# Hybrid decoder layer on 8 cores: first two x tiles loaded and squared in halves, first rows ahead of a key rounding, value products reordered

### What is the reference?

```python
def rms_norm(x, g):
    y = x * lax.rsqrt(jnp.mean(x * x, axis=-1, keepdims=True) + NORM_EPS)
    return y * g
...
ada = c @ w_ada[l] + b_ada[l]                 # (1, 3 * 1024)
shift, scale, gate = jnp.split(ada, 3, axis=-1)
h = rms_norm(x, g_norm[l]) * (1.0 + scale) + shift
proj = h @ w_in[l]                            # q, k, v, gates of both branches
qa, ka, va, za, qb, kb, vb, fb, zb, ga, gb = split_cols(proj, IN_SPLITS)
# branch A: sliding window attention; branch B: forgetting attention over all keys
y_a = (att_a * silu(za)) @ w_o_swa[l]
y_b = (att_b * silu(zb)) @ w_o_fox[l]
merged = sigmoid(ga) * y_a + sigmoid(gb) * y_b
x = x + gate * (merged @ w_out[l])
return rms_norm(x, g_final)
```

### What was edited?

The loads of x tiles 0 and 1 are issued as two halves each (four blocks of D, 512 KB), and each half has a wait of its own, so that each of the two squares of a tile waits for its own half. ScalarE rounds the first key unit after it has written the high part of tile 0's block 0, where it did so before it. For the values of the first tile, the two products with the high weights of a block come first and no longer wait for the low weights; the two with the low weights follow them. The number of products and the bytes loaded stay the same.

```diff
--- before.py
+++ after.py
@@ -450,6 +450,7 @@
         ada_loaded = [[sem(f"ada_{what}_loaded{i}") for what in ("scale", "shift")] for i in range(ADA_SLOTS)]
         ada_used = sem("ada_used")
         x_loaded = [sem(f"x_loaded{i}") for i in range(2)]
+        x_front_loaded = [sem(f"x_front_half_loaded{i}") for i in range(2)]
         raw_loaded = [sem(f"raw_loaded{i}") for i in range(RAW)]
         out_unit_loaded = [sem(f"out_unit_loaded{i}") for i in range(len(OWN_RAW))]
         first_loaded = [sem(f"first_unit_loaded{i}") for i in range(len(first_units))]
@@ -734,6 +735,11 @@
                         sp.wait_ge(own_h_lo, KT)
                     elif n > 2:
                         sp.wait_ge(h_lo, (n - 2) * KT)
+                    if n < 2:
+                        front, back = tile_halves(n)
+                        sp.dma_start(xt[:, n, front], I["x_t"][n][:, front]).then_inc(x_front_loaded[n], 16)
+                        sp.dma_start(xt[:, n, back], I["x_t"][n][:, back]).then_inc(x_loaded[n], 16)
+                        return
                     sp.dma_start(xt[:, n % 2], I["x_t"][n]).then_inc(x_loaded[n % 2], 16)
 
                 def load_ada(a):
@@ -1086,11 +1092,12 @@
                 def first_values_hi(k):
 
                     pe.wait_ge(own_h_hi, k + 1)
+                    pe.wait_ge(unit_hi, hi_no[WV[k // 2]] + 1)
+                    for b in range(2):
+                        nc.tensor.matmul(ps[:, V_BANK + b, :], h_own[:, k, b * P:(b + 1) * P], wv_hi[:, k, 0:W], start=k == 0, stop=False)
                     wait_first_lo(pe, WV[k // 2], k % 2)
                     for b in range(2):
-                        rows = h_own[:, k, b * P:(b + 1) * P]
-                        nc.tensor.matmul(ps[:, V_BANK + b, :], rows, wv_hi[:, k, 0:W], start=k == 0, stop=False)
-                        nc.tensor.matmul(ps[:, V_BANK + b, :], rows, wv_lo[:, k, 0:W], start=False, stop=False)
+                        nc.tensor.matmul(ps[:, V_BANK + b, :], h_own[:, k, b * P:(b + 1) * P], wv_lo[:, k, 0:W], start=False, stop=False)
 
                 def first_values_lo(k):
 
@@ -1424,13 +1431,16 @@
                     nc.scalar.activation(unit_parts(u)[0], raw_of(u), ACT.Copy).then_inc(unit_hi, 1)
 
                 def squares_of(n):
-                    act.wait_ge(x_loaded[n % 2], 16 * (n // 2 + 1))
+                    if n >= 2:
+                        act.wait_ge(x_loaded[n % 2], 16 * (n // 2 + 1))
 
                     if n == 2:
                         act.wait_ge(stat_done, 1)
                     elif n > 2:
                         act.wait_ge(acc_done, n - 2)
-                    for part in tile_halves(n):
+                    for i, part in enumerate(tile_halves(n)):
+                        if n < 2:
+                            act.wait_ge((x_loaded if i else x_front_loaded)[n], 16)
                         nc.scalar.activation(squares_of_tile(n)[:, part, :], xt[:, n % 2, part, :], ACT.Square).then_inc(sq_done, 1)
 
                 def root(n):
@@ -1500,9 +1510,9 @@
                 act.wait_ge(bias_ready, 1)
                 gain_of(0)
                 hi_unit(WV[0])
-                hi_unit(WK[0])
                 shift_of(0)
                 first_h_of(0, 0)
+                hi_unit(WK[0])
                 first_h_of(1, 0)
                 for k in range(1, KT):
                     gain_of(k)
```

### What did one profiled run look like?

One profiled execution on the slowest core, in us unless ns is written; L12 is line 12 of the kernel. 1 busy time (PEld: TensorE's weight loads), 2 busy tenths in 40 slices (PEclk: granted clock), 3 DMA queues, 4 the chain that ended last, 5 costly groups with the idle time before them and its releaser, 6 DMA issues.

```text
span 473.5 us, 7862 instructions; the slowest of 8 cores (470.7 to 473.5 us)
## 1 busy us (share of the span) xinstructions
PE 441.9 (93%) x2830; PEld 386.0 (82%) x2834; DVE 323.1 (68%) x606; ACT 253.3 (53%) x467; POOL 168.2 (36%) x189
## 2 busy tenths in 40 slices
PE   3499899999999999999999999999999999999992
PEld 1399799999999999999877778877767677787882
DVE  2895639667676767645498546766678988846956
ACT  3586553342424242422764667677478777784522
POOL 3356422000000000020365835758445754357450
PEclk9999999999999999999999999999999999999997
DMA  7988493568857475423745343877965666829702
GB/s 205 330 314 304 147 315 80 153 180 244 276 156 235 118 240 160 107 74 82 251 152 184 135 142 130 243 229 243 304 231 185 230 216 230 302 82 269 270 1 89
DMA packets 48031, 92.77 MB, mean 196 GB/s; under 512 B 5285, under 2 KB 32357, under 8 KB 44646
## 3 DMA queue, kind: packets, MB, share of 16 engines
q1 hardware_dynamic: 47994, 92.27, 61.7%
HBM read 72.19 MB, written 20.07 MB: 195 GB/s over the span
## 4 chain that ended last, share of the span: by engine, by line
PE 62%; DVE 11%; ACT 8%; DMA 8%; issue 6%; POOL 4%; SPq 0%; DVEq 0%; ACTq 0%; POOLq 0%
PE ps L1013 11%; PE ps L1014 10%; PE ps L1015 10%; PE ps L1051 5%; PE ps L1052 5%; PE ps L1053 5%; DMA xt<-in_x_t 4%; DMA ada_b<-in_ada_t 4%; PE ps L1329 4%; PE ps L1311 3%; PE ps L1350 2%; PE ps L1312 2%; ACT wd_hi L1421 2%; PE ps L1354 2%; ACT p L1643 1%
## 5 line engine op out<-in xcount | busy, mean ns | idle before, releaser
L660 POOL TENSOR_TENSOR wd_lo<-raw,wd_hi 128x512 fp32r<-128x512 f32 (+1 forms) x39 | 56.1, 1440 | 198.1 <-ACT wd_hi L1421 181.1
L1013 PE MATMUL ps<-wd_hi,h_own 128*128 128x512 f32 (+1 forms) x144 | 56.4, 392 | 1.5 <-DVE wd_lo L660 1.1
L1015 PE MATMUL ps<-wd_hi,h_own 128*128 128x512 f32 (+1 forms) x144 | 54.9, 381 | 0.0
L1014 PE MATMUL ps<-wd_lo,h_own 128*128 128x512 f32 (+1 forms) x144 | 54.7, 380 | 0.0
L1421 ACT ACTIVATE wd_hi<-raw 128x512 fp32r<-128x512 f32 x64 | 38.7, 627 | 18.3 <-PE ps L1015 17.3
L660 DVE TENSOR_TENSOR wd_lo<-raw,wd_hi 128x512 fp32r<-128x512 f32 (+1 forms) x38 | 29.7, 783 | 22.4 <-ACT wd_hi L1421 15.6
L1473 ACT ACTIVATE k_hi<-ps 128x512 fp32r<-128x512 f32 x16 | 9.3, 596 | 56.7 <-PE ps L1053 56.7
L2016 DVE TENSOR_TENSOR h_own<-ps,h_own 128x512 fp32r<-128x512 f32 x48 | 32.9, 686 | 9.5 <-ACT h_own L1653 9.1
L1329 PEld LDWEIGHTS ps<-ident,p 128*128 128x128 f32 x224 | 26.4, 140 | 14.3 <-DVE h_own L2016 4.8
L1329 PE MATMUL ps<-ident,p 128*128 128x128 f32 x224 | 34.2, 275 | 3.7 <-ACT p L1643 3.1
L1653 ACT ACTIVATE h_own<-ps 128x512 fp32r<-128x512 f32 x48 | 28.7, 598 | 16.2 <-PE ps L1329 16.1
(11 more groups left out here) (311 smaller groups left out, 1366.8 us busy)
## 6 DMA issues: line engine op xcount, KB each, us to landing
raw<-in_w_units SPq DMA_DIRECT2D x52, 512.0 KB, 5.0
xt<-in_x_t SPq DMA_DIRECT2D x8, 1024.0 KB, 8.5
v_parts<-v_st SPq DMA_DIRECT2D x16, 512.0 KB, 4.8
kA<-k_parts SPq DMA_DIRECT2D x8, 1024.0 KB
v<-v_parts SPq DMA_DIRECT2D x8, 1024.0 KB, 5.8
ada_b<-in_ada_t SPq DMA_DIRECT2D x8, 512.0 KB, 17.0
k_parts<-k_hi SPq DMA_DIRECT2D x64, 64.0 KB, 2.5
k_parts<-k_lo SPq DMA_DIRECT2D x64, 64.0 KB, 2.4
```

The source lines that it names most:

```text
L660: engine.tensor_tensor(lo[:, cols], raw_of(u)[:, cols], f32(hi[:, cols]), ALU.subtract).then_inc(done, 1)
L1013: nc.tensor.matmul(o, hi, w_hi, start=begin, stop=False)
L1014: nc.tensor.matmul(o, hi, w_lo, start=False, stop=False)
L1015: return nc.tensor.matmul(o, lo, w_hi, start=False, stop=end)
```

### How fast was the old version?

| what | value |
|---|---|
| time, median of 3 runs | 476.17 us (476.04 to 478.25) |
| the profiled execution's own time | 475.26 us |
| its span, slowest core (core 6) | 473.5 us |
| spans of the eight cores | 470.7 to 473.5 us |
| TensorE (PE) busy | 441.9 us, 93% |
| VectorE (DVE) busy | 323.1 us, 68% |
| ScalarE (ACT) busy | 253.3 us, 53% |
| GpSimd (POOL) busy | 168.2 us, 36% |
| mean granted TensorE clock, core 6 | 0.994 |

### What did the forecast say?

TensorE was taken as the overall limit, with x tile 1's landing and row scales, then the loads, binding locally. Of at most 1.1 us gained, 0.4 us was taken to survive: 476.2 - 0.4 = 475.8 us, range 474.6 to 477.2 us.

### What happened to the run time?

The kernel needs nearly the same time, 0.39% more.

The changed kernel takes 478.77 us (median of 15 runs) beside 476.7 us of the kernel before on the same chip: ratio 1.0039, 95% interval 1.0028 to 1.005. It is slower by about 1.9 us, where a gain of 0.4 us was forecast. A second comparison on another chip gave 1.002 (1.0004 to 1.0036), so the two put the slowdown at 0.4% and 0.2%.

What follows compares the result with a forecast made beforehand.

Steps and rivals of the forecast that it cites:

- the load stream sets the time of this stage, not the start of TensorE: From about 28 us: a w_ada load lands at 47.3 us regardless, so TensorE starting 1.1 us sooner waits 2.3 us there.
- The bytes and their order stay as they are, so this landing stays: The w_ada load issued at 28.25 us was claimed still to land 19.04 us later, at 47.3 us.
- The early squares save 1.13 us until the row scales: Second x tile, landed at 12.1 us: front half squared and added while the back lands, saving 0.70 + 0.43 us.
- The key rounding takes about nothing from this path: Path to the first value product: moving the rounding costs about nothing, since the rows wait for the scaled x.
- the reordered value products wait for nothing: First tile's value products: claimed to wait for nothing at present; no separate size given.
- The strongest way to the slower side: Start of load stream: extra issues and smaller pieces land later w_ada tiles 2.5 us later, 478.7 us; slower by over 0.5%: 0.06.

### Why was the prediction wrong?

The forecast was 475.8 us, with 476.2 us before, a gain of 0.4 us that could be 1.1 us at most; the time measured was 478.77 us beside 476.7 us. Of the 3.0 us between forecast and measurement 0.5 us is the kernel before, whose median moved from 476.2 to 476.7 us, 0.4 us is the gain that didn't come, and some 2 us are the loss. The main cause is that the halved loads of the first two x tiles run slower than whole ones, so that every load behind them lands later. By point:

- **That the load stream sets the time of this stage, not the start of TensorE: right.** With whole x loads and only the key rounding and the value products moved, TensorE's first value product came 0.5 us earlier (20.8 against 21.3 us) and the time didn't move (0.9997, interval 0.9989 to 1.0005). A gain at the start is lost, as forecast, in the wait for the w_ada tiles (the weights from which VectorE makes the gain and the shift of each block) further on.
- **"The bytes and their order stay as they are, so this landing stays": this is the step that failed, and what it left out is the main cause of the slowdown.** The bytes and the order stayed, the rate didn't. With each of the first two x tiles loaded as two halves of 512 KB with rows of 4 KB, a core gets 126 to 141 GB/s in the first 6 us where whole tiles with rows of 8 KB give 186, and by 20 us it is 0.2 to 0.3 MB behind. From there the stream runs at the same 320 GB/s and more in either kernel, with the DMA engines busy for about 0.9 of the time and more, and doesn't make it up: the load that was to land at an unchanged time, that of w_ada tile 6, is read at 47.2 us in place of 45.6, as means of eight cores. The halves alone gave 1.0016 (1.0003 to 1.0029), the whole change 1.0039 and, on another chip, 1.002; the whole change with its x loads made whole again gave 0.9997. On average over the eight cores the halves alone and the whole change cost 0.9 us each (standard errors 0.1 and 0.2), and 0.9 us is what the 0.28 MB that the whole change is behind stand for at 323 GB/s.
- **The early squares save 1.13 us until the row scales: the arithmetic was right, its premise not.** It held the landing of the second x tile fixed at 12.1 us. The last half comes 1.55 us later than the whole tile did (12.95 against 11.40 us, mean of the cores), so that the row scales aren't earlier at all (18.3 us against 17.8; with the halves alone 17.8).
- **The key rounding takes about nothing from this path, and the reordered value products wait for nothing: both wrong, without effect on the time.** In the kernel before, ScalarE came to the shift and the first rows right behind that rounding on all eight cores, and on six of them TensorE's first value product was released by GpSimd's low weights (waits of 2.0 to 3.1 us); the rows that the forecast was read from are of core 6, where it was ScalarE. Moving the rounding and the value products, with whole x loads, put the first product 0.5 us earlier. It cost nothing and brought nothing at the end.
- **The strongest way to the slower side was named, the size was off.** It was that the two extra issues and the smaller pieces slow the start of the stream; the forecast gave it 2.5 us, a time of 478.7 us and a small chance. That this is close to the 478.77 us measured is luck, since the lag was smaller and the kernel before 0.5 us slower. The trace shows a lag of the loads of about 0.9 us at 20 us and 1.6 us at w_ada tile 6, and the time moved by 1 to 2 us. A lag between none and 2.5 us wasn't considered, and so the range ended at 477.2 us.

What comes on top of this lag in the time of the slowest core goes with the clock of single cores. The slowest core took about 1.9 us more in the first comparison and 1.0 us in the second, where the average core took 0.9 us more. In the first it was in 8 of 13 executions a core with a mean granted clock of 0.992 or less. Such spans were some 3 us longer than the others (477.1 against 474.0 us), and there were 24 of 192 with the whole change, 2 of 88 with the halves alone and 13 of 448 in the kernel before. In one of them TensorE was busy for 1.29 of 3 us and was then granted 0.52 of its clock for the next 3 us. The forecast had no term for it. The counts show that the lower clock is more frequent with the whole change and goes with a longer span; that the later loads bring it isn't tested.

Two matters stay open. Why the halves are slow at the start is not known. One issue for each tile with rows of 4 KB reached 163 GB/s in the first 6 us, between the 186 of rows of 8 KB and the 126 to 141 of the halves, and had a lag of 0.21 MB at 20 us; its time, 1.0018 (0.9994 to 1.0042), isn't clear by itself, but its average core took 0.7 us more (standard error 0.1). From 3 to 5 us it ran at 313 GB/s, near the 333 of whole tiles, where two halves ran at 182 to 236. So both the short rows and the second transfer take a part, and the shares aren't settled; later loads with rows of 4 KB run at 320 GB/s. And it is open whether the moved rounding, on top of the halves, brings the lower clock of single cores more often. That it makes VectorE slower isn't borne out: VectorE's low parts of h took 11.2, 10.5 and 10.6 us in sum in three executions of the whole change, but also 10.4 us in one of the two with the halves alone and 10.8 us with a needless load in the kernel before, against 9.4 to 9.6 us in the kernel before, in the other with the halves alone and with the reordering alone.

One more load of 512 KB ahead of the w_ada tiles, with the x tiles landing as before, took 1.4 us more by medians (488.0 beside 486.56 us, on a chip with a lower clock, without an interval), which fits the 1.57 us that it stands for and bears out that the end moves with this stream.

### What carries over to other kernels?

Where a full load queue sets a stage, its head is on the critical path too: bytes that are late in the first microseconds are late at every load behind them. Splitting a load so that work can start on its first part changes how the load runs; before the split, price not only what starts earlier but also when the last part lands, and what the loads behind it lose. A whole tile with long rows, loaded at once, may beat its two halves even for the engine that waits for it. Read waits on every core and not on the slowest alone, and where the time is that of the slowest core, look at the average of the cores too: it separates a lag that all of them share from a clock that falls on one.

### What did the runs show of the hardware?

- **Neighbouring cores don't fare alike at the start.** In one execution of the whole change, cores 0 and 1 ran at 306 and 167 GB/s from 6 to 12 us, and ended with spans of 471.6 and 475.9 us; in each of the four pairs (0 and 1, 2 and 3, and so on) of that execution the core whose first 2 MB came late (12.3 to 13.2 us against 10.2 to 10.5) had the longer span, by 2.9 to 5.0 us. In the kernel before, the eight cores have their 2 MB within 9.9 to 10.9 us. The Trainium skill (HBM Reference, section "Specifications (TRN2)") states that the two cores of a domain share its bandwidth and that with both streaming each gets about the same. The trace agrees from 20 to 48 us, where the two ran at 316 and 331 GB/s, and not in the window from 6 to 12 us. In another execution of the whole change, core 2 and core 3 fell together, from 169 + 205 to 89 + 156 GB/s in the first 6 us, so it's not only one taking from the other.
- **A two-input VectorE instruction waits for GpSimd.** With the key rounding behind the first rows and nothing else but the new order of the value products, the first low part of h took 1.32 us on each of the eight cores, against 0.42 us for most others; GpSimd computed low parts of weights at that time. The Trainium skill (SBUF — State Buffer, section "Who interferes with whom") says that a VectorE instruction with two SBUF inputs contends with a GpSimd instruction that reads SBUF, that this is an exclusive lock, and that the order of issue decides which of them blocks. The trace agrees: on core 0 of the changed kernel GpSimd's instruction ran from 23.96 us for 1.31 us, and VectorE's, from 24.21 us, ended at 25.54 us.
- **The granted clock of TensorE can fall on a single core behind a wait.** In the execution of the whole change named above, core 1's TensorE was busy for 1.29 us from 40 to 43 us and then granted 0.52 of its clock from 43 to 46 us; with 1.00 again later, its mean over the span is 0.990.
- **Two transfers for a tile ran slower than one at the start.** From 3 to 5 us, as means of eight cores in one execution each, one 1 MB transfer for each tile ran at 333 GB/s with rows of 8 KB and 313 with rows of 4 KB; two of 512 KB for each tile ran at 182 to 236 GB/s with rows of 4 KB. The DMA engines were busy for 0.87 to 1.02 of the time in all of them.
